# First stage of a transformer layer kernel: x tiles transposed by feature chunk for four tiles at once, and another order of the early loads

### Which function is being tuned?

```python
def reference(x, c, w_ada, ...):
    mod = silu(c) @ w_ada + b_ada                       # 6 rows of 2048 per batch
    shift1, scale1, gate1, shift2, scale2, gate2 = split(mod, 6)
    h = layernorm(x) * (1.0 + scale1) + shift1
    mix = token_mixer(h, w_in, ...)    # one input projection, then chunked attention
                                       # and a gated linear recurrence, then w_o
    x = layernorm(ALPHA * x + gate1 * mix, ln1_g, ln1_b)
    h = layernorm(x) * (1.0 + scale2) + shift2
    return layernorm(ALPHA * x + gate2 * swiglu(h, w_ffn_in, w_ffn_out), ln2_g, ln2_b)
```

### What was edited?

Tiles 0 to 3 (group `tg` 0) and 4 to 7 (`tg` 1) are transposed by feature chunk: four 128x128 blocks, one of each tile, go into one bank, and one instruction of 512 columns copies it to `hT`; even chunks on ScalarE, odd ones on VectorE. Six chunks of `tg` 0 are transposed after `A` 5, ahead of `A` 6; all transposes of `tg` 1 come after `I` 3 of group 0. SyncE starts tiles 4 to 7 when the first history weight has landed and no longer at `A` 7, and GpSimd waits for tile 7 before it issues the loads of history groups 1 and 2. The statistics and norms of tiles 4 to 7 move behind the copies of `tg` 0.

```diff
--- before.py
+++ after.py
@@ -415,6 +415,20 @@
     def mod_row(which):
         return mflat[which * 2048:(which + 1) * 2048].unsqueeze(0).to_broadcast([128, 2048])
 
+    def chunk_bank(tg, c):
+        return 3 + c % 4 if tg == 1 else (3, 4, 5, 6, 1, 2, 3, 4, 5, 6, 3, 4, 5, 6, 3, 4)[c]
+
+    def chunk_before(tg, c):
+
+        order = [(g_, k) for g_ in range(2) for k in range(16)]
+        same = [u for u in order[:order.index((tg, c))] if chunk_bank(*u) == chunk_bank(tg, c)]
+        return same[-1] if same else None
+
+    def chunk_out(tg, c):
+
+        s_ = v_h if c % 2 == 1 else a_h
+        return s_, s_.at("xc", tg, c)
+
     def evac(name):
 
         s_ = v_ev if on_dve(name) else a_ev
@@ -504,6 +518,7 @@
             load_ada(nb)
         load_hf(0)
         load_hi(0)
+        g.wait_ge(x_in[7].h, x_in[7].at(7))
         load_hf(1)
         load_hi(1)
         load_hf(2)
@@ -595,7 +610,7 @@
 
         for T in range(4):
             x_load(T)
-        s.wait_ge(pe_unit.h, pe_unit.at("A", 7))
+        s.wait_ge(hf_in[0].h, hf_in[0].at(0))
         for T in range(4, 8):
             x_load(T)
         for d_, s_ in ((cmask, cmaskd), (gng_t, gng), (attn_t, attng)):
@@ -603,12 +618,12 @@
         s.wait_ge(a_mod.h, a_mod.at("T1"))
         mod_out[0].inc(s.dma_start(out=mscr[0:32, :], in_=modT[0:32, :]), "all", by=16)
         s.wait_ge(mod_out[0].h, mod_out[0].at("all"))
-        s.wait_ge(pe_tr.h, pe_tr.at("x", 3, 3))
+        s.wait_ge(pe_tr.h, pe_tr.at("xc", 0, 15))
         S1_in.inc(s.dma_start(out=S1bc[:], in_=mod_row(1)), "row", by=16)
         SH1_in.inc(s.dma_start(out=SH1bc[:], in_=mod_row(0)), "row", by=16)
         x_load(8)
         x_load(9)
-        s.wait_ge(pe_tr.h, pe_tr.at("x", 7, 3))
+        s.wait_ge(pe_tr.h, pe_tr.at("xc", 1, 15))
         x_load(10)
         x_load(11)
         for T in range(12, 16):
@@ -707,8 +722,8 @@
         def need_h(*tiles):
             for T in tiles:
                 if T < 8:
-                    once(a_h, "x", T, 2)
-                    once(v_h, "x", T, 3)
+                    once(a_h, "xc", T // 4, 14)
+                    once(v_h, "xc", T // 4, 15)
                 else:
                     once(a_h, "x", T, 1)
 
@@ -779,6 +794,19 @@
                 pe_unit.inc(mm, *name)
 
 
+        def x_chunk(tg, c, *tiles):
+
+            bank = chunk_bank(tg, c)
+            if 4 * tg in tiles and chunk_before(tg, c) is not None:
+                sem, count = chunk_out(*chunk_before(tg, c))
+                pe.wait_ge(sem.h, count)
+            for T in tiles:
+                sem = v_norm if T == 7 else a_norm
+                once(sem, "x", T)
+                mm = pe.transpose(ps[bank][:, (T % 4) * 128:(T % 4 + 1) * 128], xrow[T][:, c * 128:(c + 1) * 128], ident_f[:])
+            if 4 * tg + 3 in tiles:
+                pe_tr.inc(mm, "xc", tg, c)
+
         once(consts, "first")
         once(a_const, "c_act")
         for nb in range(8):
@@ -789,19 +817,9 @@
                 for k in range(16):
                     mm = pe.matmul(ps[7][:, col:col + 1], slot16[i][:, k, j * 128:(j + 1) * 128], c_act[:, k:k + 1], start=k == 0, stop=k == 15)
             pe_unit.inc(mm, "A", nb)
-
-        def x_tr(T):
-            sem = v_norm if T >= 6 else a_norm
-            pe.wait_ge(sem.h, sem.at("x", T))
-            for q in range(4):
-                if T > 0 and q % 2 == 0:
-                    pe.wait_ge(a_h.h, a_h.at("x", T - 1, q))
-                elif T > 0:
-                    pe.wait_ge(v_h.h, v_h.at("x", T - 1, q))
-                for c4 in range(4):
-                    c = q * 4 + c4
-                    mm = pe.transpose(ps[3 + q][:, c4 * 128:(c4 + 1) * 128], xrow[T][:, c * 128:(c + 1) * 128], ident_f[:])
-                pe_tr.inc(mm, "x", T, q)
+            if nb == 5:
+                for c in range(6):
+                    x_chunk(0, c, *range(4))
 
         def ln_tr(T):
             pe.wait_ge(v_ln.h, v_ln.at("b", T))
@@ -809,8 +827,8 @@
                 if T > 8:
                     pe.wait_ge(a_h.h, a_h.at("x", T - 1, hf))
                 else:
-                    pe.wait_ge(a_h.h, a_h.at("x", 7, 2))
-                    pe.wait_ge(v_h.h, v_h.at("x", 7, 3))
+                    pe.wait_ge(a_h.h, a_h.at("xc", 1, 14))
+                    pe.wait_ge(v_h.h, v_h.at("xc", 1, 15))
                 for c8 in range(8):
                     c = hf * 8 + c8
                     mm = pe.transpose(psb[5 + hf][:, c8 * 128:(c8 + 1) * 128], hrow[:, c * 128:(c + 1) * 128], ident_b[:])
@@ -821,7 +839,7 @@
             if tg == 1 or gr > 0:
                 pe.wait_ge(v_tok.h, v_tok.at("h", gr if tg == 1 else gr - 1, 1 - tg))
             else:
-                pe.wait_ge(a_h.h, a_h.at("x", 7, 0))
+                pe.wait_ge(a_h.h, a_h.at("xc", 1, 12))
             for hh in range(2):
                 for t in range(4):
                     mm = pe.transpose(psb[3][:, t * 256 + hh * 128:t * 256 + (hh + 1) * 128], hkh[tg][:, hh, t * 128:(t + 1) * 128], ident_b[:])
@@ -832,7 +850,7 @@
             if tg == 1 or gr > 0:
                 pe.wait_ge(v_state.h, v_state.at("h", gr if tg == 1 else gr - 1, 1 - tg))
             else:
-                pe.wait_ge(v_h.h, v_h.at("x", 7, 1))
+                pe.wait_ge(v_h.h, v_h.at("xc", 1, 13))
             once(a_ev, "I", gr, 4 * tg + 3)
             for hh in range(2):
                 hs = slice(hh * 128, (hh + 1) * 128)
@@ -843,8 +861,8 @@
 
         once(v_mod, "sc1")
         pe_tr.inc(pe.transpose(ps[7][0:32, 128:256], modfm[:, 0:32], ident_f[:]), "mod1")
-        for T in range(4):
-            x_tr(T)
+        for c in range(6, 16):
+            x_chunk(0, c, *range(4))
         for gr in range(4):
             unit("F", gr, 0, 0)
             unit("F", gr, 0, 1)
@@ -852,17 +870,16 @@
                 k_tr(gr - 1, 0)
             unit("I", gr, 0)
             unit("I", gr, 1)
-            if gr == 0:
-                x_tr(4)
-            else:
+            if gr > 0:
                 k_ds(gr - 1, 0)
             unit("I", gr, 2)
-            if gr == 0:
-                x_tr(5)
             unit("I", gr, 3)
             if gr == 0:
-                x_tr(6)
-                x_tr(7)
+                for T in range(4, 8):
+                    for c in range(4):
+                        x_chunk(1, c, T)
+                for c in range(4, 16):
+                    x_chunk(1, c, *range(4, 8))
             else:
                 k_tr(gr - 1, 1)
             unit("F", gr, 1, 0)
@@ -1322,15 +1339,11 @@
                 x_norm(T - 1)
         x_norm(3)
 
-        def x_quarter(T, q):
-            a.wait_ge(pe_tr.h, pe_tr.at("x", T, q))
-            if T == 0 and q == 0:
+        def x_chunk(tg, c):
+            a.wait_ge(pe_tr.h, pe_tr.at("xc", tg, c))
+            if tg == 0 and c == 0:
                 a.wait_ge(v_mod.h, v_mod.at("sc1"))
-            for c4 in range(4):
-                c = q * 4 + c4
-                ins = act(hT[T // 4][:, c, (T % 4) * 128:(T % 4 + 1) * 128], ps[3 + q][:, c4 * 128:(c4 + 1) * 128], AF.Identity,
-                          scale=modfm[:, 16 + c:17 + c], bias=modfm[:, c:c + 1])
-            a_h.inc(ins, "x", T, q)
+            a_h.inc(act(hT[tg][:, c, :], ps[chunk_bank(tg, c)], AF.Identity, scale=modfm[:, 16 + c:17 + c], bias=modfm[:, c:c + 1]), "xc", tg, c)
 
         def h_half(T, hf):
             a.wait_ge(pe_tr.h, pe_tr.at("hrow", T, hf))
@@ -1366,35 +1379,32 @@
                     a.wait_ge(v_state.h, v_state.at("h", gr - 1, 0))
                 a_gate.inc(act(gex[:].unsqueeze(2), hbb[1][:, :, 511:512], AF.Exp), "gex", gr)
 
-        for T in range(4):
-            x_quarter(T, 0)
-            x_quarter(T, 2)
+        for c in range(0, 16, 2):
+            x_chunk(0, c)
         a.wait_ge(pe_tr.h, pe_tr.at("mod1"))
         a_mod.inc(act(modT[0:32, :], ps[7][0:32, 128:256], AF.Copy), "T1")
-        for T in (4, 5):
-            x_rstd(T)
-            x_norm(T)
         for gr in range(4):
             tables_silu()
             h_tanh(gr, 0, 0)
             h_tanh(gr, 0, 1)
             h_i(gr, 0)
+            if gr == 0:
+                tables_exp()
+                x_rstd(4)
             h_i(gr, 1)
             if gr == 0:
-                tables_exp()
-                x_rstd(6)
-                x_rstd(7)
-                x_quarter(4, 0)
-                x_quarter(4, 2)
+                x_norm(4)
             h_i(gr, 2)
             if gr == 0:
-                x_quarter(5, 0)
-                x_quarter(5, 2)
+                x_rstd(5)
+                x_norm(5)
             h_i(gr, 3)
             if gr == 0:
-                for T in (6, 7):
-                    x_quarter(T, 0)
-                    x_quarter(T, 2)
+                x_rstd(6)
+                x_norm(6)
+                x_rstd(7)
+                for c in range(0, 16, 2):
+                    x_chunk(1, c)
                 tables_silu()
             h_tanh(gr, 1, 0)
             h_tanh(gr, 1, 1)
```

(36 more changed lines are left out.)

### Where does the old version spend its time?

One profiled execution on the slowest core, in us unless ns is written; L12 is line 12 of the kernel. 1 busy time (PEld: TensorE's weight loads), 2 busy tenths in 40 slices (PEclk: granted clock), 3 DMA queues, 4 the chain that ended last, 5 costly groups with the idle time before them and its releaser, 6 DMA issues.

```text
span 1980.8 us, 32893 instructions; the slowest of 8 cores (1976.3 to 1980.8 us)
## 1 busy us (share of the span) xinstructions
PE 1806.0 (91%) x12284; PEld 982.1 (50%) x12284; DVE 855.9 (43%) x1468; ACT 610.6 (31%) x1272; POOL 177.3 (9%) x330
## 2 busy tenths in 40 slices
PE   0148999999999999998989999999999999999997
PEld 0135666575766566554444444444444444444443
DVE  2036664688888836665798000000011000023068
ACT  2036462466667646663346100000000000000000
POOL 2100010101010010101010100110000001000000
PEclk9999999999999999998999999999999999999999
DMA  9999442375846295549793695754543346776575
GB/s 194 169 210 239 97 95 74 68 122 105 157 72 104 44 151 101 97 82 212 235 182 117 100 153 88 121 101 76 107 84 61 68 85 111 155 160 115 120 196 207
DMA packets 67419, 249.39 MB, mean 126 GB/s; under 512 B 8032, under 2 KB 8512, under 8 KB 61888
## 3 DMA queue, kind: packets, MB, share of 16 engines
q0 software_dynamic: 46080, 167.79, 51.2%
q1 hardware_dynamic: 21184, 79.50, 12.1%
HBM read 391.91 MB, written 23.12 MB: 210 GB/s over the span
## 4 chain that ended last, share of the span: by engine, by line
PE 78%; DMA 10%; DVE 5%; ACT 3%; issue 3%; POOL 0%; DVEq 0%; SPq 0%; ACTq 0%; POOLq 0%
PE pp_S L1224 15%; PE pp_ps L1224 15%; PE pp_ps L777 9%; PE pp_ps L773 8%; PE pp_H L1239 6%; PE pp_S L1239 6%; DMA sb_slot<-w_ada 5%; PE pp_ps L1239 4%; PE pp_S L773 2%; PE pp_S L777 2%; PE pp_S L930 2%; PE pp_H L942 2%; DMA sb_x1p<-xs 2%; DMA mscr<-sb_modT 1%; PE pp_ps L1134 1%
## 5 line engine op out<-in xcount | busy, mean ns | idle before, releaser
L1224 PE MATMUL pp_S<-sb_h2T,sb_half 128*128 128x512 bf16 x1408 | 313.4, 381 | 6.6 <-ACT sb_h2T L1283 6.6
L1224 PE MATMUL pp_ps<-sb_h2T,sb_half 128*128 128x512 bf16 x1408 | 311.0, 379 | 0.0
L773 PE MATMUL pp_ps<-sb_hT,sb_half 128*128 128x512 bf16 x1104 | 257.4, 385 | 6.7 <-DVE sb_hT L1755 4.9
L1224 PEld LDWEIGHTS pp_S<-sb_h2T,sb_half 128*128 128x128 bf16 x1408 | 137.6, 98 | 172.1 <-issue 10.0
L1224 PEld LDWEIGHTS pp_ps<-sb_h2T,sb_half 128*128 128x128 bf16 x1408 | 136.9, 98 | 163.9
L773 PEld LDWEIGHTS pp_ps<-sb_hT,sb_half 128*128 128x128 bf16 x1104 | 105.6, 99 | 123.9 <-issue 14.9
L777 PE MATMUL pp_ps<-sb_half,sb_hT 128*128 128x256 bf16 x1344 | 161.2, 274 | 0.1
L2163 DVE TENSOR_TENSOR sb_actT<-sb_sgb,pp_ps 128x512 bf16<-128x512 f32 x44 | 30.3, 688 | 261.9 <-PE pp_ps L1224 261.9
L2163 DVE TENSOR_TENSOR sb_actT<-sb_sgb,pp_S 128x512 bf16<-128x512 f32 x44 | 30.2, 687 | 261.3 <-PE pp_S L1224 261.1
L777 PEld LDWEIGHTS pp_ps<-sb_half,sb_hT 128*128 128x128 bf16 x1344 | 129.0, 98 | 15.3 <-issue 0.4
L1239 PE MATMUL pp_H<-sb_ringE,sb_actT 128*128 128x512 bf16 x528 | 129.5, 379 | 0.0
(11 more groups left out here) (209 smaller groups left out, 2357.4 us busy)
## 6 DMA issues: line engine op xcount, KB each, us to landing
sb_half<-w_f POOLq DMA_DIRECT2D x88, 512.0 KB, 11.9
sb_slot<-w_ada POOLq DMA_DIRECT2D x64, 512.0 KB, 16.0
sb_half<-w_in POOLq DMA_DIRECT2D x64, 512.0 KB, 15.1
sb_ringE<-w_f POOLq DMA_DIRECT2D x44, 512.0 KB, 7.5
sb_xb<-xs SPq DMA_DIRECT2D x16, 1024.0 KB, 18.6
sb_slot<-w_o POOLq DMA_DIRECT2D x20, 512.0 KB, 19.3
sb_adaR<-w_adam POOLq DMA_DIRECT2D x16, 512.0 KB, 9.4
sb_x1p<-xs SPq DMA_DIRECT2D x8, 1024.0 KB, 13.7
```

The source lines that it names most:

```text
L773: mm = pe.matmul(bank, w[:, kc, c0:c0 + 128], hT[tg][:, kc, :], start=kc == 0, stop=kc == 15)
L1224: mm = pe.matmul(ps[b_ + part], slot8[2 * i + part][:, kc, c0:c0 + 128], h2T[:, kc, th_ * 512:(th_ + 1) * 512], start=kc == 0, stop=kc == 15)
```

### What were the times without the change?

| what | value |
|---|---|
| time, median of 3 runs | 1986.73 us (1985.85 to 1987.23) |
| time of the profiled execution | 1982.34 us |
| span of the profiled core | 1980.8 us |
| PE busy | 1806.0 us, 91% |
| DVE, ACT, POOL busy | 855.9, 610.6, 177.3 us |
| chain that ended last | PE 78%, DMA 10%, DVE 5%, ACT 3% |

### What was predicted before the run?

Bounds in turn: copies to hT, arrival of tiles 4 to 7, arrival of tiles 8 and 9, with DMA full from 110 to 200 us. The sum is 9 us: 1986.7 - 9 = 1977.7, rounded to 1978 us, range 1970 to 1984.

### Faster or slower?

New time over old: 0.9958, so close to no change.

| | before | changed kernel |
|---|---|---|
| time, median of 5 runs | 1986.73 us (1985.85 to 1987.53) | 1979.12 us (1976.93 to 1979.65) |
| ratio to before | | 0.9958, 95% interval 0.9947 to 0.9969 |
| time of the profiled execution | 1982.34 us | 1979.65 us |
| span of the slowest core | 1980.8 us | 1977.9 us |

The change makes the kernel 7.6 us faster by the medians, 6.2 to 10.5 us by the interval of the ratio.

What follows compares the result with a forecast made beforehand.

Steps and rivals of the forecast that it cites:

- Step 1: Copies of tiles 0 to 3 to hT: wider copies at 0.6 us each start F near 130 us, 9 us earlier.
- Step 2: Tiles 4 to 7: tile 7 lands near 145 us, normalised by 152; F near 160.5 us, 10 us earlier.
- Step 3: Arrival of tiles 8 and 9: tile 9 near 175 us, so k_tr moves 8 to 9 us earlier.
- The strongest case against: After 145 us held-back weights and tiles 8 and 9 crowd; group 1 or k_tr starts 3 us later: 1990 us.

### Why was the prediction right, and where it was not?

Forecast were 1978 us and a gain of 9 us; measured were 1979.12 us and 7.6 us (6.2 to 10.5). That the total is so near is in part luck. The forecast took its 9 us from the third step, the move of `k_tr(0, 0)`, and that step gave 3.9 us; another 3.1 us arose behind it, where the forecast had nothing.

**The main cause.** Of the 7.0 us by which the changed kernel leads at the first matmul of the feed-forward, 3.9 us are there at `k_tr(0, 0)`. This first step of group 1 that needs VectorE's recurrence chain starts at the later of two ends: TensorE's own units ahead of it, and the chain behind tile 9's statistics. In the kernel before both came together, 73.7 and 73.8 us after the last `w_ada` unit. The wide copies with the early transposes move the first, the order of the loads the second, and neither moves the kernel much alone: with the copies alone it took 1981.68 us (ratio 0.9989, 0.9969 to 1.0009) and `k_tr` stood at 74.5 us, with the loads alone 1983.58 us (0.9990, 0.9979 to 1.0001) and 74.4 us. Together `k_tr` moves to 69.9 us. The remaining 3.1 us have no one cause, as told below.

**Step 1, first F 9 us earlier: right in kind, near in size.** Measured from the last `w_ada` unit it is 8.4 us. The price of 0.6 us for a copy was too low: it was read from a tanh of 512 columns with float32 out, and the copies take 0.78 us on ScalarE and 0.81 us on VectorE, started every 0.68 and 0.72 us. Nor did the forecast have the transposes in it: seven of the sixteen copies of the profiled core wait for TensorE, up to 0.93 us each, since eight transposes take 1.91 us at the low clock for 1.04 us at the full one. The low clock is no effect of the change, as the first transposes of the kernel before take 1.91 us too.

**Step 2, F on tiles 4 to 7 10 us earlier: right in kind, 8.0 us.** Tile 7 lands by 149.20 us, when GpSimd, which waits for it, goes on, for the 145 us that was forecast: SyncE, which now waits for the first history weight, starts these tiles only at 129.31 us, 7.3 us after the last `w_ada` unit has started, for 1.9 us in the kernel before (profiled cores). GpSimd's wait for tile 7, which holds the weights back, is what brings the tile early: without it the statistics start at 37.4 us after the last `w_ada` unit for 26.0, and F on these tiles at 54.7 for 43.2 us. Tile 7 is normalised at 157.3 us (155.92 and 1.35), not by 152, and F on these tiles starts 9.7 us behind that, at 167.01 us, where 8 us were forecast.

**Step 3, k_tr 8 to 9 us earlier by a tile 9 at 175 us: wrong.** Tile 9's statistics start at 183.7 us in the median (185.42 us on the profiled core), 3.9 us earlier than before when counted from the last `w_ada` unit, and k_tr moves by the same 3.9 us. Tile 8 did move 8.2 us, but tile 9 stands 7.2 us behind it where it stood 2.9 us before. The forecast let tiles 8 and 9 share the DMA with the held-back weights but gave that no price in this step. The weights come back in one piece: GpSimd issues all eight loads of groups 1 and 2 at 149.20 us, just ahead of tiles 8 and 9 at 152.85 us, as the timeline of the changed kernel, core 1, shows for GpSimd:

```profile
149.20 4.23 POOL L445 DMA_DIRECT2D sb_half<-w_in  x8 [47.72 <-DMA sb_xb<-xs]
```

and for SyncE's queue:

```profile
152.85 47.22 SPq L609 DMA_DIRECT2D sb_xb<-xs  x5
```

Counted from the last `w_ada` unit of the profiled core, tiles 8 and 9 are issued at 30.8 us for 46.1 us before, 15.2 us earlier, and for tile 9 only 3.9 us of that are left when it lands. With group 2's weights held until tile 9 has landed, tile 9's statistics start at 55.8 us instead of 61.3, k_tr at 65.7 instead of 69.9 (the move that was forecast), and the kernel takes 1972.77 us (ratio to before 0.9943, 0.9927 to 0.9959). The Trainium skill, DMA: Bandwidth & Descriptors, in Queues, rings and completion order, says that each DMA engine takes turns between the queues that it has work for; tile 9 coming earlier as soon as the other queue has half its loads agrees with that, though no run here separates the rule from a plain limit of the memory.

**What was not in the sum: 3.1 us behind k_tr, some of it clock.** The forecast said that behind 200 us the gain stays as it is. The strongest case against, crowding behind 145 us, was the right worry, at the size of 5.8 us (the lead of 9.7 us at the start of group 1 cut to 3.9 us at k_tr), and not the whole gain. Behind k_tr the lead grows again to 7.0 us at the first matmul of the feed-forward. 1.8 us of that arises between the first and the last attention scores, and about 0.8 us of it is clock. Before, TensorE waits 2.28 us ahead of the first scores and is then granted the low level, 0.50 (1.2 GHz), for some 3.4 us, on all eight cores; after, VectorE takes up its last copy of the queries 0.35 us sooner, TensorE waits 1.93 us and keeps 1.00. This goes with the copies and not with the loads: with the wide copies in any order of loads the wait was 1.93 us and the clock 1.00 on all 32 cores of four traces, with the old copies the wait was 2.28 us and the clock fell on 14 of 16. The two cores with the old copies whose clock didn't fall take 332.3 and 332.6 us from the first to the last scores, their six neighbours in the same kernel 333.1 to 333.6 us, and the 32 cores with the wide copies 331.3 to 331.6 us: 0.8 us between the medians is the clock, and 0.9 us more is there without it. So the clock is also only a small part of why the changed kernel without GpSimd's wait for tile 7, whose k_tr is 3.0 us later than before, is still 2.4 us faster than before (ratio 0.9988, 0.9979 to 0.9997). The Trainium skill, TensorE: Matmul & The Clock Gate, What's actually happening, describes the low clock as the default that activity releases; the low level behind the longer of two waits agrees, and so do the first transposes of the opening, at 1.91 us for eight. Two of sixteen cores kept the full level behind the same 2.28 us.

**What stays open.** Why VectorE takes up the last query copy 0.35 us sooner, with its code there unchanged, is not shown; it has 49 instructions fewer ahead of it, and no run takes that apart. Nor is it shown where the 0.9 us in attention come from that are not clock. Of the other 1.3 us of the lead, 0.8 us arise by the transposes of tile 8 and 0.7 us between the last scores and the feed-forward, less 0.2 us between; they are the size of the differences between cores. The kernel with the loads alone gains 2.3 us behind k_tr as well, with the old copies, so a part may be no more than the one trace of the kernel before. The wide copies, the early transposes and the later place of the statistics were only run together, so which of them moves TensorE's end is not shown. The changed kernel and the one in which group 2's weights also wait for tile 9 were not run side by side, so the 6 us between them rest on their traces and on each one's comparison with the kernel before.

### What carries over to other kernels?

Where two engines' chains meet, look up both ends before a change is priced: if they come together, as 73.7 and 73.8 us here, one side alone buys little, and with both the gain is that of the side that moves less. Holding a load back frees the DMA for what is wanted first, but the held loads come back in one piece, so hold them until the last tile that is wanted ahead of them (here tile 9) and not the first few. And a lead that is measured early is to be followed to the stages behind: it was cut by 5.8 us within 13 us, and grew by 3.1 us in stages that the change doesn't touch. What a lower clock costs is best taken from cores of the same kernel with and without it: a lower mean clock alone would have said 1.8 us, and it was about 0.8.

### What did the runs show of the hardware?

- A wait of TensorE of 2.28 us was followed by the low clock in 14 of 16 core traces, one of 1.93 us at the same place in none of 32; the low level lasted about 3.4 us. By the median of the cores of one kernel it cost 0.8 us over the whole of attention.
- The granted clock of the profile reads 1.00 in the opening of the kernel before, yet eight transposes took 1.91 us there and 1.06 us a few us later: check the column against the length of an instruction whose length at either level is known. In the changed kernel the clock rose to 1.00 while TensorE did nothing but such transposes.
- Wider copies out of PSUM with scale and shift: 0.78 us on ScalarE and 0.81 us on VectorE for 512 columns with bf16 out, started every 0.68 and 0.72 us back to back; the same 512 columns as four copies were 1.51 us on ScalarE. Two instructions at the same width cost different times: ScalarE's tanh of 512 columns to float32 took 0.60 us.
- The same loads ran 2% slower from one execution to the next (the eighth block of w_ada at 122.5 us for 119.7, unchanged up to there). Counted from the start of the program, step 3 would have seemed a gain of 1.1 us and not 3.9.
